# The weight stream of a hybrid decoder block in loads of 2 MB instead of 1 MB

## The chip, the cores and the metric

The kernel runs on the eight cores of one Trainium2 chip, in one launch. The metric is the device time of the slowest core, in microseconds (us); the time of a kernel is the median over its runs.

## The reference

One layer of a decoder, on 256 tokens of 1024 features, all float32:

```
h = rmsnorm(x)
b, c, h_c, q, k, v = split(h @ w_in)            # six parts of 512 columns
y_conv = b * causal_dwconv3(c * h_c)
y_attn = attention(q, k, v)                     # 8 heads of 64, one block of 256 keys, causal
x = x + concat(rmsnorm(y_conv), rmsnorm(y_attn)) @ w_out
x = x + peer(rmsnorm(x))                        # experts chosen by product keys
out = rmsnorm(x)

peer: per token and head (8 heads): q = x @ w_query; top 16 of 128 keys on each half;
      top 16 of the 256 sums; sum over the 16 experts of softmax * gelu(down . x) * up
```

## The kernel before

**Work and cores.** Each core owns 32 of the 256 tokens. It computes K and V for all 256 tokens itself and all else for its own tokens, so every core streams all the weights. No data goes between cores.

**The stream.** The weights lie in HBM in the order of use, cut into 48 units of 128 partitions x 1024 floats (0.524 MB): K units 0 to 3 (`K0`), V units 4 to 7 (`V0`), q and b units 8 to 15 (`QB0`), c and h units 16 to 23 (`CH0`), the two halves of w_out in units 24 to 27 (`ATT0`) and 28 to 31 (`CONV0`), and the query weights of two rounds in units 32 to 39 and 40 to 47 (`WQ0`). They go through `ring`, an SBUF buffer of `RING` = 20 units. SP issues the loads (L267, L273): pairs of units, 1 MB each in rows of 8192 bytes, with one semaphore for each of the ten places of a pair. The last two units of round 0 (38 and 39, `SINGLES`) come as two loads of half a MB, so that TensorE can take the first before the second has landed. TensorE uses the units in order and counts them up in `unit_used`; SP waits for that count before it loads over a used pair. Its queue also carries `x_cols` (the tokens, first of all), gains and mask behind the load of unit 4, and the keys of the two rounds, behind the load of `CONV0` and near the end.

**K and V.** K0 is multiplied in plain float32 as soon as it has landed (L695). The other K units and the V units are split in a high and a low part: ACT copies the unit rounded (`high`, L353), DVE or GpSimd subtracts (`low`, L259), and TensorE adds three products (L703 to L705 for K, L741 to L743 for V). Between K and V lie the sums of squares for the first norm (L711 to L731).

**The middle.** q and b (L680, the helper `quarters`), c and h (L761) with the attention in between, the output projection, then the query weights of round 0, the scores (L839) and on DVE the choice of experts.

**The experts.** GpSimd gathers them with indirect DMAs (L322): 32 gathers of 128 rows, 8 KB each (down and up weights), into the same ring, in ten homes of two units. A gather waits for its home and for the gather four before it, so four are under way. DVE forms the dot product with `x_wide` (L633), ACT the gelu (L433), TensorE adds up the weighted rows (L680). The last two gathers go in halves of 4 KB rows (L332, L337). Round 1's query is worked out while round 0's gathers run.

Of the kernel before, what the change touches and what calls it, by code (L numbers as in the profile page):

```python
# [6 lines left out]
P = 128  # L7
# [4 lines left out]
D = 1024  # L12
KC = D // P
# [13 lines left out]
K0, V0, QB0, CH0, ATT0, CONV0, WQ0 = 0, 4, 8, 16, 24, 28, 32  # L27
UNITS = WQ0 + ROUNDS * KC
RING = 20
SINGLES = WQ0 + KC - 2  # L30
SPLIT0 = K0 + 1
SPLITS = 3
GATHERS = ROUNDS * TOPK
HOMES = RING // 2
# [11 lines left out]
def low_by_pool(n):  # L46
    return n % 2 == 1 and n > SPLIT0


def lows(n, by_pool):  # L50

    return sum(low_by_pool(m) == by_pool for m in range(SPLIT0, n + 1))


def home(g):
# [4 lines left out]
def block_kernel(nc, all_T, stream, keys, hidden, gains, experts, out):  # L60
# [3 lines left out]
    with ctx:  # L64
        def sb(name, shape, dt=f32):
            return ctx.enter_context(nc.sbuf_tensor(name, shape, dt))

        def sem(name):
            return ctx.enter_context(nc.semaphore(name))


        ring = sb("ring", [P, RING, D])

        x_cols = sb("x_cols", [P, KC * T + COLUMNS])
# [90 lines left out]
        def bank(b, first, *shape):  # L165
# [22 lines left out]
        key_ps = [bank(6, 2 * P, 2, NKEYS), bank(7, 2 * P, 2, NKEYS)]  # L188
        end_ps, end_sum_ps = bank(2, 0, QUARTER), bank(3, 0, 1)

        loaded = [sem(f"loaded{s}") for s in range(HOMES)]
        single_loaded = [sem(f"single_loaded{i}") for i in range(2)]
        gathered = [sem(f"gathered{s}") for s in range(HOMES)]
        late_down = [sem(f"late_down{s}") for s in range(LATE)]
        late_up = [sem(f"late_up{s}") for s in range(LATE)]
# [1 line left out]
        x_loaded, mask_loaded, gains_loaded, own_turned, own_ready, out_stored = map(  # L197
            sem, ("x_loaded", "mask_loaded", "gains_loaded", "own_turned", "own_ready", "out_stored"))
        unit_used, memsets_done, iota_ready, consts_ready = map(
            sem, ("unit_used", "memsets_done", "iota_ready", "consts_ready"))  # L200
# [47 lines left out]

        def wait_unit(eng, n):

            if n in (SINGLES, SINGLES + 1):
                eng.wait_ge(single_loaded[n - SINGLES], 16)
            else:
                eng.wait_ge(loaded[n // 2 % HOMES], 16 * (n // RING + 1))

        def low(eng, n, done):

# [3 lines left out]

        @block.sync
        def _(sp):
            def load_pair(n):

                at = n % RING
                sp.dma_start(ring[:, at:at + 2, :].rearrange("p a d -> p (a d)"), stream[n // 2]  # L267
                             ).then_inc(loaded[n // 2 % HOMES], 16)

            def load_singles():  # L270

                for i in range(2):
                    sp.dma_start(ring[:, (SINGLES + i) % RING, :],  # L273
                                 stream[SINGLES // 2].rearrange("(u a) (b d) -> u (a b) d", u=2, b=2)[i]
                                 ).then_inc(single_loaded[i], 16)

            sp.dma_start(x_cols[:, :], all_T).then_inc(x_loaded, 16)
            for n in range(0, UNITS, 2):
                if n >= RING:

                    sp.wait_ge(unit_used, n - RING + 2)
                if n == SINGLES:
                    load_singles()
                else:
                    load_pair(n)
                if n == V0:
                    sp.dma_start(gains_sb[:, :], gains).then_inc(gains_loaded, 16)
                    sp.dma_start(mask[:, :, :], hidden.rearrange("p (b t) -> p b t", t=T)).then_inc(mask_loaded, 16)
                if n in (CONV0, UNITS - 4):

                    sp.wait_ge(x_summed, 1)
                    r, part = int(n != CONV0), 2 * GROUPS
                    sp.dma_start(keys_sb[:, r * part:(r + 1) * part, :],
                                 keys[r].rearrange("p (h n) -> p h n", n=NKEYS)
                                 ).then_inc(keys_loaded[r], 16)
            sp.wait_ge(result_ready, 1)
            sp.dma_start(out, result[:, :]).then_inc(out_stored, 16)
            sp.wait_ge(out_stored, 16)
# [43 lines left out]
        def _(act):  # L342
# [5 lines left out]
            def high(n):  # L348

                wait_unit(act, n)  # L350
                if n - SPLITS >= SPLIT0:
                    act.wait_ge(unit_used, n - SPLITS + 1)
                act.activation(hi[:, n % SPLITS, :], ring[:, n % RING, :], ACT.Copy).then_inc(hi_ready, 1)  # L353
# [317 lines left out]
        def _(pe):  # L671
            def wait_split(n):

                by_pool = low_by_pool(n)
                pe.wait_ge(lo_by_pool if by_pool else lo_by_dve, lows(n, by_pool))
# [9 lines left out]
            for n in range(K0, V0):  # L685
                target = k_ps[:, n - K0, :]
                if n < SPLIT0:

                    wait_unit(pe, n)
                    for k in range(KC):  # L690
                        if k % 2:
                            pe.wait_ge(h_by_act, k // 2 + 1)
                        else:
                            pe.wait_ge(h_by_dve, k // 2 + 1)
                        done = pe.matmul(target, ring[:, n % RING, k * P:(k + 1) * P], h_T[:, k, :],  # L695
                                         start=(k == 0), stop=(k == KC - 1))
                else:
                    wait_split(n)
                    for k in range(KC):
                        if n == SPLIT0 and k % (KC // 2) == 0:  # L700
                            pe.wait_ge(h_lo_ready, k // (KC // 2) + 1)
                        part = slice(k * P, (k + 1) * P)
                        pe.matmul(target, hi[:, n % SPLITS, part], h_hi[:, k, :], start=(k == 0), stop=False)  # L703
                        pe.matmul(target, hi[:, n % SPLITS, part], h_lo[:, k, :], start=False, stop=False)  # L704
                        done = pe.matmul(target, lo[:, n % SPLITS, part], h_hi[:, k, :], start=False,  # L705
                                         stop=(k == KC - 1))
                done.then_inc(unit_used, 1)
# [41 lines left out]
            for n in range(QB0, CH0):  # L749
                wait_unit(pe, n)  # L750
                k = n - QB0
                quarters(h_T[:, k, HALO:HALO + OWN], ring[:, n % RING, :], qb_ps, k == 0, k == KC - 1
                         ).then_inc(unit_used, 1)
# [201 lines left out]
```

## Time and profile before

| | |
|---|---|
| time, median of 3 runs | 194.85 us (194.7 to 194.87) |
| the profiled execution | 194.94 us |
| its span, from first to last instruction, slowest core (core 3) | 193.1 us |
| spans of the eight cores | 190.8 to 193.1 us |
| bytes moved by DMA on that core | 61.17 MB, of them 33.56 MB by the gathers |
| TensorE, VectorE, ScalarE, GpSimd busy | 53%, 45%, 20%, 26% |

The profile is of one execution, on the slowest core. Times within it count from the start of the span. An engine is called by the profile's names: PE is TensorE's multiplication, PEld its weight load, DVE is VectorE, ACT ScalarE, POOL GpSimd, SP SyncE; a q behind a name is the engine's sequencer. In lines with a digit for each slice, the digit is the busy share in tenths. Between the span and the execution's own time lie 1.84 us.

### The profile page before, as it was taken

Reading aid. Unit: us, or ns where it says so; the run is one execution under the profiler, and the core shown is the slowest. Engines: PE = TensorE matmul, PEld = TensorE weight load, DVE = VectorE, ACT = ScalarE, POOL = GpSimd, SP = SyncE. Lnnn points to the kernel's source line nnn. Section 1 sums busy time; section 2 is a strip of 40 time slices with the busy share of each in tenths; the row PEclk is TensorE's granted clock in tenths of the full one; section 3 lists DMA queues with packets and bytes.
Section 4 is the critical chain, followed back from the end, with each engine's and each line's share of the span. In section 5 each row is a group of like instructions: output and inputs, shape, how many; then the busy total and the mean of one; then the engine's idle time right before and its main releaser. Section 6 shows DMA issues by size and latency. Waiting matters only on the chain.

```text
span 193.1 us, 2111 instructions; the slowest of 8 cores (190.8 to 193.1 us)
## 1 busy us (share of the span) xinstructions
PE 101.8 (53%) x826; PEld 52.7 (27%) x826; DVE 86.1 (45%) x213; ACT 39.2 (20%) x71; POOL 49.5 (26%) x43
## 2 busy tenths in 40 slices
PE   0049999999998674590525200755144413442162
PEld 0039997874243231220101100211011100111021
DVE  1165908000024610972533698884525443453551
ACT  2177226203062031013004003010000000000031
POOL 1000540400000000260444233345435252547000
PEclk9999886998899999555765555555555555555555
DMA  5999999999999999999999999999999999999930
GB/s 138 271 304 335 346 333 338 341 344 355 324 345 347 326 347 347 343 339 292 310 336 344 334 350 334 346 350 327 336 343 344 344 343 343 339 348 308 293 156 27
DMA packets 9138, 61.17 MB, mean 317 GB/s; under 512 B 1028, under 2 KB 1156, under 8 KB 2216
## 3 DMA queue, kind: packets, MB, share of 16 engines
q0 software_dynamic: 4896, 33.56, 51.4%
q1 hardware_dynamic: 4232, 27.49, 42.8%
q8 instruction: 6, 0.10, 0.2%
q14 instruction: 4, 0.03, 0.0%
HBM read 60.91 MB, written 0.13 MB: 316 GB/s over the span
## 4 chain that ended last, share of the span: by engine, by line
DMA 64%; PE 25%; issue 4%; DVE 3%; POOL 1%; ACT 1%; SPq 0%; POOLq 0%; DVEq 0%; ACTq 0%
DMA ring<-in_experts,expert 43%; DMA ring<-in_stream 16%; DMA ring<-in_experts,late_rows 6%; PE psum L680 4%; PE psum L695 3%; PE psum L741 2%; PE psum L761 2%; PE psum L742 2%; PE psum L743 2%; PE psum L705 2%; PE psum L704 2%; PE psum L703 2%; DVE ring L633 1%; POOL ring L332 1%; PE psum L724 1%
## 5 line engine op out<-in xcount | busy, mean ns | idle before, releaser
L680 PE MATMUL psum<-ring,spread 128*32 128x256 f32 x256 | 30.3, 622 | 61.7 <-DVE spread L640 61.7
L322 POOL DMA_INDIRECT ring<-in_experts,expert x30 | 36.8, 1227 | 95.8 <-DMA ring<-in_experts,expert 46.6
L633 DVE SCALAR_TENSOR_TENSOR ring<-ring,x_wide 128x1024 f32<-128x1024 f32 x32 | 38.9, 1225 | 35.4 <-DMA ring<-in_experts,expert 34.8
L680 PEld LDWEIGHTS psum<-ring,spread 128*32 128x32 f32 x256 | 9.3, 155 | 82.1 <-DVE spread L640 75.0
L433 ACT ACTIVATE gelu<-dots,stats 128x2 f32<-128x2 f32 x16 | 4.7, 296 | 78.1 <-DVE ring L633 78.1
L680 PE MATMUL psum<-ring,ffn_T 128*32 128x256 f32 x128 | 12.2, 510 | 9.3 <-DMA ring<-in_stream 8.9
L259 POOL TENSOR_TENSOR lo<-ring,hi 128x1024 fp32r<-128x1024 f32 x3 | 7.2, 2394 | 30.1 <-ACT hi L353 30.1
L695 PE MATMUL psum<-h_T,ring 128*128 128x256 f32 x16 | 5.6, 525 | 12.1 <-DMA ring<-in_stream 12.1
L502 DVE TENSOR_REDUCE stats<-psum 128x2 f32<-128x512 f32 x1 | 0.7, 692 | 19.3 <-PE psum L781 19.3
L353 ACT ACTIVATE hi<-ring 128x1024 fp32r<-128x1024 f32 x7 | 7.4, 1052 | 8.4 <-PE psum L705 3.4
L761 PE MATMUL psum<-ring,h_T 128*64 128x512 f32 x32 | 8.4, 633 | 0.0
L680 PEld LDWEIGHTS psum<-ring,ffn_T 128*32 128x32 f32 x128 | 3.9, 131 | 16.5 <-DMA ring<-in_stream 13.3
L695 PEld LDWEIGHTS psum<-h_T,ring 128*128 128x128 f32 x16 | 4.3, 278 | 13.0 <-DMA ring<-in_stream 12.1
L703 PE MATMUL psum<-h_hi,hi 128*128 128x256 f32 x24 | 7.3, 304 | 0.0
L705 PE MATMUL psum<-h_hi,lo 128*128 128x256 f32 x24 | 7.1, 297 | 0.0
L704 PE MATMUL psum<-h_lo,hi 128*128 128x256 f32 x24 | 7.1, 297 | 0.0
L741 PE MATMUL psum<-hi,h_hi 128*128 128x512 f32 x16 | 7.0, 437 | 0.0
L742 PE MATMUL psum<-lo,h_hi 128*128 128x512 f32 x16 | 6.8, 426 | 0.0
L566 DVE MAX8 top<-psum 128x8 f32<-128x128 f32 x4 | 1.0, 290 | 12.7 <-PE psum L839 12.7
L743 PE MATMUL psum<-hi,h_lo 128*128 128x512 f32 x16 | 6.6, 414 | 0.0
L640 DVE TENSOR_TENSOR spread<-spread,gelu 128x64 f32<-128x64 f32 x16 | 3.6, 225 | 5.8 <-ACT gelu L433 5.8
L259 DVE TENSOR_TENSOR lo<-ring,hi 128x1024 fp32r<-128x1024 f32 x4 | 4.9, 1222 | 1.8 <-ACT hi L353 1.8
(158 smaller groups left out, 143.9 us busy)
## 6 DMA issues: line engine op xcount, KB each, us to landing
ring<-in_stream SPq DMA_DIRECT2D x23, 1024.0 KB, 20.7
x_cols<-in_all_T SPq DMA_DIRECT2D x1, 1038.0 KB, 8.0
squares_keys<-in_keys SPq DMA_DIRECT2D x2, 512.0 KB, 18.0
ring<-in_stream SPq DMA_DIRECT2D x2, 512.0 KB, 18.7
ring<-in_experts,expert POOLq DMA_INDIRECT x30, 11.5
out_x<-x_att SPq DMA_DIRECT2D x1, 128.0 KB, 1.7
mask<-in_hidden SPq DMA_DIRECT2D x1, 64.0 KB, 15.4
ring<-in_experts,late_rows POOLq DMA_INDIRECT x4, 10.6
```

The source lines that it names most:

```text
L259: eng.tensor_tensor(lo[:, n % SPLITS, :], ring[:, n % RING, :], hi[:, n % SPLITS, :].bitcast(f32), ALU.subtract).then_inc(done, 1)
L322: pool.indirect_dma_start(ring[:, 2 * home(g):2 * home(g) + 2, :].rearrange("p a d -> p (a d)"), None, experts, bass.IndirectOffsetOnAxis( ...
L633: dve.scalar_tensor_tensor(down_of(g), down_of(g), 1.0, x_wide[:, :, :].rearrange("p c n -> p (c n)"), ALU.mult, ALU.mult, accum_out=dots[ ...
L680: done = pe.matmul(target[c * OWN:(c + 1) * OWN, :], left, rows[:, c * QUARTER:(c + 1) * QUARTER], start=start, stop=stop)
L695: done = pe.matmul(target, ring[:, n % RING, k * P:(k + 1) * P], h_T[:, k, :], start=(k == 0), stop=(k == KC - 1))
L703: pe.matmul(target, hi[:, n % SPLITS, part], h_hi[:, k, :], start=(k == 0), stop=False)
L704: pe.matmul(target, hi[:, n % SPLITS, part], h_lo[:, k, :], start=False, stop=False)
L705: done = pe.matmul(target, lo[:, n % SPLITS, part], h_hi[:, k, :], start=False, stop=(k == KC - 1))
L741: pe.matmul(target, h_hi[:, k, part], hi[:, n % SPLITS, cols_], start=(k == 0), stop=False)
L742: pe.matmul(target, h_hi[:, k, part], lo[:, n % SPLITS, cols_], start=False, stop=False)
L743: done = pe.matmul(target, h_lo[:, k, part], hi[:, n % SPLITS, cols_], start=False, stop=(k == KC - 1))
L761: done = pe.matmul(ch_ps[i * NEAR:(i + 1) * NEAR, :], h_T[:, k, 0:NEAR], ring[:, n % RING, i * HALF_D:(i + 1) * HALF_D], start=(k == 0), s ...
```

## The change

All units up to the last four of round 0's query go in loads of four units: 2 MB, with rows of 16384 bytes. The last four of that round are loaded as two, one and one, round 1's query as two loads of four. The host lays the stream out to match. Each load has a semaphore of its own, so that `wait_unit` looks up the load that holds a unit and waits for it; a load waits until all the units that it overwrites are used.

```diff
-SINGLES = WQ0 + KC - 2
+QUERY = WQ0 + KC
+LOADS = [(n, 4) for n in range(0, QUERY - 4, 4)] + [(QUERY - 4, 2), (QUERY - 2, 1), (QUERY - 1, 1)] + [
+    (n, 4) for n in range(QUERY, UNITS, 4)]
...
+def load_of(n):
+
+    return next(i for i, (first, size) in enumerate(LOADS) if first <= n < first + size)
...
-        loaded = [sem(f"loaded{s}") for s in range(HOMES)]
-        single_loaded = [sem(f"single_loaded{i}") for i in range(2)]
+        loaded = [sem(f"loaded{i}") for i in range(len(LOADS))]
...
-            if n in (SINGLES, SINGLES + 1):
-                eng.wait_ge(single_loaded[n - SINGLES], 16)
-            else:
-                eng.wait_ge(loaded[n // 2 % HOMES], 16 * (n // RING + 1))
+            eng.wait_ge(loaded[load_of(n)], 16)
...
-            def load_pair(n):
-
+            sp.dma_start(x_cols[:, :], all_T).then_inc(x_loaded, 16)
+            for i, (n, size) in enumerate(LOADS):
+                if n + size > RING:
+
+                    sp.wait_ge(unit_used, n + size - RING)
                 at = n % RING
-                sp.dma_start(ring[:, at:at + 2, :].rearrange("p a d -> p (a d)"), stream[n // 2]
-                             ).then_inc(loaded[n // 2 % HOMES], 16)
-
-            def load_singles():
-
-                for i in range(2):
-                    sp.dma_start(ring[:, (SINGLES + i) % RING, :],
-                                 stream[SINGLES // 2].rearrange("(u a) (b d) -> u (a b) d", u=2, b=2)[i]
-                                 ).then_inc(single_loaded[i], 16)
-
-            sp.dma_start(x_cols[:, :], all_T).then_inc(x_loaded, 16)
-            for n in range(0, UNITS, 2):
-                if n >= RING:
-
-                    sp.wait_ge(unit_used, n - RING + 2)
-                if n == SINGLES:
-                    load_singles()
-                else:
-                    load_pair(n)
+                sp.dma_start(ring[:, at:at + size, :].rearrange("p a d -> p (a d)"),
+                             stream[n * P * D:(n + size) * P * D].rearrange("(p x) -> p x", p=P)
+                             ).then_inc(loaded[i], 16)
                 if n == V0:
...
-    singles = stream[SINGLES:SINGLES + 2].reshape(P, 2 * D)
-    stream = np.ascontiguousarray(stream.reshape(UNITS // 2, 2, P, D).transpose(0, 2, 1, 3)).reshape(UNITS // 2, P, 2 * D)
-    stream[SINGLES // 2] = singles
+    stream = np.concatenate([stream[n:n + size].transpose(1, 0, 2).reshape(-1) for n, size in LOADS])
```

## Rows read from the trace of the kernel before

**Rows 1.** The page: span, DMA engines over 40 slices, queues (packets, MB, share).

```profile
span 193.1 us, 2111 instructions; the slowest of 8 cores (190.8 to 193.1 us)
...
DMA  5999999999999999999999999999999999999930
...
q1 hardware_dynamic: 4232, 27.49, 42.8%
q8 instruction: 6, 0.10, 0.2%
```

**Rows 2.** The chain of waits in order of time: start, us, what.

```profile
1.18 10.90 DMA ring<-in_stream
12.12 5.60 PE psum L695 x16
...
54.98 19.29 DMA ring<-in_stream
...
82.29 12.94 DMA ring<-in_experts,expert
```

**Rows 3.** SP in order of time, two narrow stretches: start, us, instruction.

```profile
37.54 0.33 SPq L267 DMA_DIRECT2D ring<-in_stream  x1
...
43.28 0.33 SPq L267 DMA_DIRECT2D ring<-in_stream  x1
```

**Rows 4.** DMA issues of the same two stretches: KB, us to landing.

```profile
ring<-in_stream SPq DMA_DIRECT2D x1, 1024.0 KB, 13.9
...
ring<-in_stream SPq DMA_DIRECT2D x1, 1024.0 KB, 11.3
```

**Rows 5.** SP's queue from 0 to 13.5 us, then from 0 to 44.7 us.

```profile
q1 hardware_dynamic: 427, 3.17, 83.0%
...
q1 hardware_dynamic: 1924, 13.74, 94.7%
```

**Rows 6.** SP's queue from 24 to 40 us, GpSimd's from 180 to 185 us.

```profile
q1 hardware_dynamic: 738, 5.38, 99.8%
...
q0 software_dynamic: 432, 1.59, 96.9%
```

**Rows 7.** ACT in order of time from 12 us; in brackets idle time before, and releaser.

```profile
15.62 1.06 ACT L353 ACTIVATE hi<-ring 128x1024 fp32r<-128x1024 f32 x1 [2.32 <-DMA ring<-in_stream]
```

**Rows 8.** Busy time of the engines in three stretches, granted clock, DMA share, GB/s.

```profile
core 3: us, PE busy (x) PEld busy (x) DVE busy (x) ACT busy (x) POOL busy (x), PEclk, DMA share, GB/s
12.12:26.99 14.87, 14.87 (x89) 13.95 (x90) 9.46 (x8) 7.11 (x7) 4.39 (x2) 0.92 0.99 329
26.99:30.69 3.70, 3.70 (x31) 2.73 (x30) 1.62 (x1) 2.10 (x3) 0.40 (x1) 0.72 1.02 337
30.69:43.25 12.56, 12.56 (x56) 10.01 (x56) 2.67 (x4) 2.56 (x4) 2.40 (x1) 0.87 1.00 339
```

**Rows 9.** SP in order of time, the end of the span.

```profile
191.01 0.35 SPq L297 DMA_DIRECT2D out_x<-x_att  x1
```

**Rows 10.** Busy time in stretches behind that issue, columns as in rows 8.

```profile
191.40:191.80 0.40, 0.00 (x0) 0.00 (x0) 0.00 (x0) 0.00 (x0) 0.00 (x0) 0.50 0.00 0
191.80:192.20 0.40, 0.00 (x0) 0.00 (x0) 0.00 (x0) 0.00 (x0) 0.00 (x0) 0.50 0.82 284
```

**Rows 11.** SP of cores 0 and 6 from 40.5 us, in order of time.

```profile
core 0 of [0, 1, 2, 3, 4, 5, 6, 7], span 192.5 us
...
41.37 1.55 SPq L267 DMA_DIRECT2D ring<-in_stream  x2
...
core 6 of [0, 1, 2, 3, 4, 5, 6, 7], span 192.7 us
...
44.24 1.36 SPq L267 DMA_DIRECT2D ring<-in_stream  x2
```

**Rows 12.** ACT and DVE in order of time from 84 us.

```profile
86.15 1.02 ACT L438 ACTIVATE x_wide<-psum 128x1024 f32<-128x1024 f32 x1 [9.68 <-PE psum L868]
...
91.93 1.22 DVE L633 SCALAR_TENSOR_TENSOR ring<-ring,x_wide 128x1024 f32<-128x1024 f32 x1 [3.27 <-DMA ring<-in_experts,expert]
...
101.63 1.23 DVE L633 SCALAR_TENSOR_TENSOR ring<-ring,x_wide 128x1024 f32<-128x1024 f32 x1 [1.81 <-DMA ring<-in_experts,expert]
```

## The prediction

> **What bounds the kernel now.** I read the page first, for the row of the DMA engines over the span. It stands at 9 from the second slice almost to the end [rows 1]: the sixteen engines are never without work, and no slice in the middle shows a gap. Then the chain of waits, in order of time. It begins with the first weight load, runs through TensorE until the singles are issued, and from there on is DMA: the end of the stream, then the gathers back to back [rows 2]. So two things limit the kernel: the bytes, at some 340 GB/s [rows 8], and, ahead of 55 us, TensorE, which frees ring slots and so decides when SP may issue. As long as SP issues before the engines run dry, TensorE's pace costs nothing. A microsecond in which the engines stand empty is lost, because the bytes behind it do not change and every gather waits for the stream: round 0's query needs unit 39, and the experts need that query.
>
> The third view is SP's issues, with the time to landing. The load of units 24 and 25 goes out at 37.54 and that of 26 and 27 at 43.28 [rows 3]; they land at 37.54 + 13.9 = 51.4 and 43.28 + 11.3 = 54.6, 3.2 us apart [rows 4], which is the pace of the bytes. The first waits for `unit_used` >= 6, the second for >= 8, the end of the V units. How near is that to running dry? The 24 units ahead of unit 24 are 24 x 0.524 = 12.58 MB; `x_cols` is 1.063 MB, mask and gains 0.08 MB: 13.72 MB. The queue had moved 13.74 MB by 44.7 us [rows 5]. So if nothing behind unit 23 is issued, the engines are empty at about 44.7.
>
> **The change, part by part.**
>
> *The first unit comes later.* TensorE starts K0 at 12.12, when the load of units 0 and 1 has landed (1.18 + 10.90) [rows 2]. Now units 0 to 3 land as one. The bytes and their order are the same, so they land when units 2 and 3 land now: ACT's split of unit 2 waits for that load and starts at 15.62 [rows 7]. The shift is 15.6 - 12.1 = 3.5 us. Lower bound: 3.16 MB (`x_cols` and four units) had moved by 13.5 [rows 5], so at least 13.6, a shift of 1.5. I take 3.5, the landing of the very same bytes.
>
> Does the shift reach the end of V? TensorE is busy for the whole of K (14.87 of 14.87 us), of the sums (3.70 of 3.70) and of V (12.56 of 12.56) [rows 8]; there is no idle time to absorb it. ACT's splits of units 1 and 2 now start at 15.6 and 16.7, at 1.06 us each [rows 7], and lie with DVE's half of them beside K0's 5.60 us [rows 2]. So V ends 3.5 later, at 46.8. The clock is the unknown: it was granted at 0.92, 0.72 and 0.87 in the three stretches [rows 8]. V at full clock would take 12.56 x 0.87 = 10.9 us, 1.6 less; at 0.72 it would take 15.2, 2.6 more. I take 12.56, the row itself.
>
> *SP waits for more.* A load at n waited for `unit_used` >= n - 18, and now for n - 16. Units 20 to 23 go out at >= 4, the end of K: 27.0 + 3.5 = 30.5, long before the engines are dry. Units 24 to 27 go out at >= 8, the end of V: 43.28 + 3.5 = 46.78. Nothing is queued between. Behind this wait on SP stand all later loads; they need >= 12 and more, which TensorE reaches quickly. How long from issue to first byte? The output store is issued at 191.01 [rows 9]; no byte moves before 191.8, and then they do [rows 10]: 0.8 us. First bytes at 47.6. The engines are empty from 44.7 to 47.6: **2.9 us**. Today the same point is passed with the 24/25 load queued for 7 us.
>
> Either half alone would not open it: with the present start, >= 8 comes at 43.28 and the bytes at 44.1, 0.6 us in time; with the present waits and the late start, units 24 and 25 go out at 37.54 + 3.5 = 41.0, and 26 and 27 at 46.8 with first bytes at 47.6, against 44.7 + 3.1 = 47.8 for running dry. It takes both.
>
> *The other cores.* The kernel ends with its slowest core. On core 0 the load behind V goes out at 41.37, on core 6 at 44.24 [rows 11]. With the same 3.5 + 0.8 and the same 44.7, the gap is 1.0 on core 0 (192.5 -> 193.5), 2.9 on core 3 (193.1 -> 196.0) and 3.8 on core 6 (192.7 -> 196.5). The slowest would be at 196.5, **3.4 us** above 193.1.
>
> *What becomes of the rest.* Units 24 to 27 land near 47.6 + 2.1 MB / 341 GB/s + 3 us = 57; four CH units are used when the singles go out at 55.0 [rows 2], so at 58.5 in the new order, and four more come before unit 24 is read: covered. The singles keep their place, now 3 us later in the byte order. Unit 44 now lands with unit 47, so `x_wide` comes later than 86.15. The first dot starts at 91.93 and is set by its gather, the fourth at 101.63 [rows 12]. If `x_wide` came even 8 us later, DVE, at 1.2 us a dot, would have caught up by the fourth. Cover enough; without it, a late dot would delay the freeing of homes and so the gathers. Gains, mask and keys move behind one more load each, far ahead of their readers. The semaphores, 14 for 12, and 11 fewer issues (14 loads for 25) cost or save nothing: SP idles in its waits.
>
> *Rows of 16384 bytes.* 2944 rows of 8 KB become 1536, of which 1408 are of 16 KB. An 8 KB row took 99.8% x 16 x 16 us / 657 = 389 ns (5.38 MB), a 4 KB row of the late gathers 96.9% x 16 x 5 us / 388 = 200 ns (1.59 MB) [rows 6]. Two 4 KB rows cost 400, so a row's fixed part is some 11 ns: an estimate, 1408 x 11 / 16 = 1.0 us saved. The only 16 KB packets of the trace are six instruction fetches: 0.2% x 16 x 193.1 / 6 = 1.03 us each [rows 1], against 2 x 0.389 = 0.78; at that price the stream would take 1408 x 0.25 / 16 = 22 us more. They are another queue's, one at a time on one engine; the 8 KB rows of the same queue are nearest, so I take zero.
>
> The rows show the stream at 329 to 339 GB/s with the DMA share at 0.99 to 1.02 [rows 8]. The Trainium skill (HBM Reference, Specifications (TRN2)) gives each core of a pair that streams together about 358 GB/s: the memory and not the row would be the limit. By that rule the term is zero, by the row difference -1.0 us.
>
> **The sum.** Profiled execution 194.94 (span 193.1 and 1.84 around it) + 3.4 = 198.3; the execution was 0.09 above the median of 194.85, so 198.2.
>
> **The rivals.**
>
> *Larger rows and loads pay: faster.* The stream itself (units 0 to 39 up to 74 us) would run faster. For it: the fixed part above. Against it: the engines are already at full share. Price: -1.0 us, 193.8, if no gap opens. It decides only where V is so quick that the gap is under 1.0, as on core 0. A page's rule stands behind it: the Trainium skill (DMA: Bandwidth & Descriptors, Bandwidth) fits a DMA as about 2.0 us plus its bytes and advises large ones; with 11 fewer that would be an estimated 22 us. The landings 3.2 us apart show that the fixed parts already overlap here.
>
> *The engines don't run dry: no change.* With the shift at its bound of 1.5 the gap is 0.9; with V at full clock it is 1.3; with both, 0: 194.85. For it: the clock differs between cores. Against: eight cores must all be lucky.
>
> *V slower still.* At clock 0.72, the gap is 2.9 + 2.6 = 5.5: 200.4. This is the top end of my own case.
>
> *16 KB rows move slower*, as the fetches do: any part of 22 us, above 200.4.
>
> **How the numbers follow.** Gap of 1 to 5.5 us: 0.70, most likely 198.2, its own range 195.8 to 200.4. Rows pay, 193.8: 0.13. No change, 194.85: 0.11. Slower rows: 0.06. A measurement here tells about 0.2%, 0.4 us, from nothing. Faster 0.13, same 0.11, slower 0.70 + 0.06 = 0.76. The range is 194.0 to 200.4: it leaves out the slower rows and most of the faster case.
>
> **What would show it.** K0 at about 15.6 in place of 12.12; the load of units 24 to 27 issued at the end of V near 46.8; a slice near 45 to 48 us with the DMA row well under 9; unit 39's wait and all gathers some 3 us later; the same 340 GB/s elsewhere. Wrong would be: a K0 near 13.6, V ending before 44 on all cores, no gap, or a stream whose GB/s differs by over 2% from now.

## The result, and the profile after

The changed kernel takes 199.26 us (median of 4 runs, 198.68 to 199.57) against 194.81 (194.7 to 194.87): ratio 1.0225, 95% interval 1.0206 to 1.0243, slower by 4.45 us. The forecast was 198.2 within 194.0 to 200.4. Some executions run at a lower granted clock on part of the cores and take longer; they are left out where times are compared.

The page of the changed kernel, profiled in an execution of 198.68 us on core 4, its slowest: span, DMA engines over 40 slices, GB/s moved, queues. It answers to [rows 1].

```profile
span 196.8 us, 2100 instructions; the slowest of 8 cores (192.1 to 196.8 us)
...
DMA  5999999992999999999999999999999999999950
GB/s 150 276 310 331 350 320 346 353 326 83 320 280 326 340 298 366 345 334 335 338 341 345 348 338 351 343 336 355 343 321 343 298 338 323 341 350 340 306 218 27
...
q1 hardware_dynamic: 2648, 27.49, 42.6%
```

The bytes are the same 27.49 MB on SP's queue. The tenth slice, from 44.3 to 49.2 us, stands at 2, with 83 GB/s: a hole in the one resource that had none. The two slices behind it are at 320 and 280.

The chain of waits of the changed kernel, its start (start, us, what), which answers to [rows 2]:

```profile
1.18 13.67 DMA ring<-in_stream
14.89 5.80 PE psum L685 x16
```

K0 (now L685) starts at 14.89, as its load of four units has landed at 1.18 + 13.67. Before it was 12.12. Busy time in the three stretches of TensorE, to be set against [rows 8]; the line numbers of the split products are now L693 to L695 and L731 to L733:

```profile
core 4: us, PE busy (x) PEld busy (x) DVE busy (x) ACT busy (x) POOL busy (x), PEclk, DMA share, GB/s
14.89:30.10 15.21, 15.21 (x90) 14.18 (x91) 7.80 (x6) 6.85 (x6) 4.46 (x2) 0.91 1.00 337
30.10:33.90 3.80, 3.80 (x31) 2.87 (x30) 1.79 (x2) 2.30 (x4) 0.30 (x1) 0.72 1.05 349
33.90:46.32 12.42, 12.42 (x52) 9.90 (x56) 2.50 (x3) 2.34 (x4) 2.40 (x1) 0.88 0.83 294
```

TensorE is busy throughout again and its stretches are about as long as before (31.43 us in all, 31.13 before), so the late start is carried to the end of V, 46.32. There SP issues the load of units 24 to 27, which had waited for it:

```profile
46.35 0.33 SPq L273 DMA_DIRECT2D ring<-in_stream  x1
```

The engines around that issue, in stretches of 2 and 4 us:

```profile
42.00:44.00 2.00, 2.00 (x11) 1.65 (x10) 0.00 (x0) 0.00 (x0) 0.00 (x0) 1.00 0.91 360
44.00:46.00 2.00, 2.00 (x11) 1.58 (x9) 0.00 (x0) 0.00 (x0) 0.00 (x0) 1.00 0.23 98
46.00:48.00 2.00, 2.00 (x35) 1.07 (x36) 0.00 (x0) 1.27 (x2) 0.00 (x0) 1.00 0.00 0
48.00:50.00 2.00, 2.00 (x38) 1.07 (x32) 0.00 (x0) 0.02 (x1) 0.00 (x0) 1.00 0.74 262
50.00:52.00 2.00, 2.00 (x8) 0.47 (x8) 0.00 (x0) 0.89 (x3) 0.00 (x0) 0.81 1.20 360
52.00:56.00 4.00, 4.00 (x26) 1.16 (x24) 0.69 (x1) 0.03 (x2) 0.00 (x0) 0.81 0.96 262
56.00:60.00 4.00, 4.00 (x18) 1.33 (x15) 0.86 (x2) 2.87 (x6) 0.00 (x0) 0.81 0.96 311
```

The last two columns tell it. From 42 to 50 us the share falls short of full by 2 x (0.09 + 0.77 + 1.00 + 0.26) = 4.2 us. From 52 to 60 the engines are at 0.96, yet move 262 and 311 GB/s where the stream had 339 [rows 8]: 4 x 77 + 4 x 28 = 420 KB less, another 1.2 us. The two don't add up in full, as the stretch from 50 to 52 stands above full (1.20, 360 GB/s): counted in bytes, 42 to 60 us fall 1.65 MB short of 339 GB/s, which is 4.9 us.

And the same between issue and first byte, in stretches of 0.4 and 0.2 us (the profile books a packet where it starts):

```profile
48.00:48.40 0.40, 0.40 (x12) 0.26 (x8) 0.00 (x0) 0.00 (x0) 0.00 (x0) 1.00 0.00 0
...
48.40:48.60 0.20, 0.20 (x8) 0.13 (x4) 0.00 (x0) 0.00 (x0) 0.00 (x0) 1.00 0.00 0
48.60:48.80 0.20, 0.20 (x10) 0.13 (x4) 0.00 (x0) 0.00 (x0) 0.00 (x0) 1.00 2.06 655
```

The first bytes come at 48.6, 2.3 us behind the issue. [rows 9, 10] had 0.8 for the output store.

### The profile page after: what moved, and what is told of

Read it like the earlier page. It is cut to its first block, busy times and chain, and to the rows that moved or that the text cites. A ratio compares the mean times of both kernels' runs of the same rounds, so it can differ in the third digit from the quotient of the medians.

```text
span 196.8 us, 2100 instructions; the slowest of 8 cores (192.1 to 196.8 us)
## 1 busy us (share of the span) xinstructions
PE 102.9 (52%) x826; PEld 53.9 (27%) x826; DVE 85.9 (44%) x213; ACT 39.2 (20%) x71; POOL 48.5 (25%) x43
## 3 DMA queue, kind: packets, MB, share of 16 engines
q1 hardware_dynamic: 2648, 27.49, 42.6%
## 4 chain that ended last, share of the span: by engine, by line
DMA 64%; PE 28%; issue 3%; DVE 2%; ACT 1%; POOL 1%; SPq 0%; POOLq 0%; DVEq 0%
DMA ring<-in_experts,expert 41%; DMA ring<-in_stream 18%; DMA ring<-in_experts,late_rows 5%; PE psum L670 5%; PE psum L751 5%; PE psum L685 3%; PE psum L731 2%; PE psum L732 2%; PE psum L733 2%; PE psum L694 2%; PE psum L695 2%; PE psum L693 2%; DVE ring L623 1%; POOL ring L322 1%; PE psum L714 1%
## 5 line engine op out<-in xcount | busy, mean ns | idle before, releaser
L312 POOL DMA_INDIRECT ring<-in_experts,expert x30 | 36.0, 1201 | 97.2 <-DVE expert L595 43.6
L670 PE MATMUL psum<-ring,ffn_T 128*32 128x256 f32 x128 | 11.5, 499 | 8.7 <-DMA ring<-in_stream 8.3
L685 PE MATMUL psum<-h_T,ring 128*128 128x256 f32 x16 | 5.8, 540 | 14.9 <-DMA ring<-in_stream 14.9
L751 PE MATMUL psum<-ring,h_T 128*64 128x512 f32 x32 | 9.6, 712 | 0.0
L685 PEld LDWEIGHTS psum<-h_T,ring 128*128 128x128 f32 x16 | 4.5, 286 | 15.8 <-DMA ring<-in_stream 14.9
L693 PE MATMUL psum<-h_hi,hi 128*128 128x256 f32 x24 | 7.3, 305 | 0.0
L695 PE MATMUL psum<-h_hi,lo 128*128 128x256 f32 x24 | 7.1, 298 | 0.0
L731 PE MATMUL psum<-hi,h_hi 128*128 128x512 f32 x16 | 7.0, 438 | 0.0
L733 PE MATMUL psum<-hi,h_lo 128*128 128x512 f32 x16 | 6.7, 418 | 0.0
```

The source lines that it names most:

```text
L312: pool.indirect_dma_start(ring[:, 2 * home(g):2 * home(g) + 2, :].rearrange("p a d -> p (a d)"), None, experts, bass.IndirectOffsetOnAxis( ...
L670: done = pe.matmul(target[c * OWN:(c + 1) * OWN, :], left, rows[:, c * QUARTER:(c + 1) * QUARTER], start=start, stop=stop)
L731: pe.matmul(target, h_hi[:, k, part], hi[:, n % SPLITS, cols_], start=(k == 0), stop=False)
L733: done = pe.matmul(target, h_lo[:, k, part], hi[:, n % SPLITS, cols_], start=False, stop=(k == KC - 1))
L751: done = pe.matmul(ch_ps[i * NEAR:(i + 1) * NEAR, :], h_T[:, k, 0:NEAR], ring[:, n % RING, i * HALF_D:(i + 1) * HALF_D], start=(k == 0), s ...
```

## Experiments

Three sets, each against the kernel before on its own chip (195.37, 195.25 and 195.10 us). The theory: the cost is the stretch in which the DMA engines stand empty, and it takes both the late first unit and the wait for four used units to open it. The rivals: one of the two alone, or the 2 MB loads with 16 KB rows by themselves.

**The first load in two again.**

```diff
-LOADS = [(n, 4) for n in range(0, QUERY - 4, 4)] + ...
+LOADS = [(0, 2), (2, 2)] + [(n, 4) for n in range(4, QUERY - 4, 4)] + ...
```

> Only the first load of four is cut back into two of two units; all else as in the changed kernel (rows of 16 KB, waits for four units). Gap theory: K0 starts near 11 to 12 again and V ends near 43; the load of units 24 to 27 goes out there, and as the restart took about 2 us in the changed kernel, a gap of 0 to 1.5 us is left: 194.8 to 196.3. Rival, the wait for four units alone costs it: about 199. Rival, the 16 KB rows cost it: about 199, and the gap need not be there.

Measured: 196.21 us, ratio 1.0037 (1.0014 to 1.0061). Five sixths of the cost are gone, with the wait for four units and the 16 KB rows in place. The profile of its slowest core still has a small hole, as V ended at 44.0 there:

```profile
42.00:44.00 2.00, 2.00 (x12) 1.37 (x14) 0.00 (x0) 0.00 (x0) 0.00 (x0) 0.81 0.86 311
44.00:46.00 2.00, 2.00 (x33) 1.11 (x36) 0.00 (x0) 1.26 (x2) 0.00 (x0) 0.81 0.39 164
46.00:48.00 2.00, 2.00 (x36) 1.02 (x28) 0.00 (x0) 0.00 (x0) 0.00 (x0) 0.81 0.83 287
```

**The load of units 24 to 27 in two.**

```diff
-... [(n, 4) for n in range(0, QUERY - 4, 4)] + ...
+... [(n, 4) for n in range(0, ATT0, 4)] + [(ATT0, 2), (ATT0 + 2, 2)]
+    + [(n, 4) for n in range(CONV0, QUERY - 4, 4)] + ...
```

> Only the load of units 24 to 27 is cut into two of two units, so that the first of them waits for 6 used units in place of 8; the first load keeps its four. Gap theory: the first goes out near 41, in time, the second at the end of V near 46.5, just as the queue runs dry: 194.8 to 196.5. Rival, the late start alone costs it: about 199. Rival, the 16 KB rows: about 199.

Measured: 196.03 us, 1.0038 (1.0014 to 1.0063). The late start alone costs as little as the wait alone. Either cut removes most of it, so neither rival that names one half alone holds. Its slowest core over the same stretch, no hole:

```profile
42.00:44.00 2.00, 2.00 (x10) 1.65 (x10) 0.00 (x0) 0.00 (x0) 0.00 (x0) 1.00 1.02 373
44.00:46.00 2.00, 2.00 (x23) 1.23 (x25) 0.00 (x0) 0.53 (x1) 0.00 (x0) 1.00 0.90 328
46.00:48.00 2.00, 2.00 (x44) 1.23 (x40) 0.00 (x0) 0.74 (x2) 0.00 (x0) 1.00 1.10 311
```

**Both cuts.**

> Both cuts; the other loads stay at 2 MB with 16 KB rows. Gap theory: no slice near 45 us under 9, and 194.4 to 195.2, the time before; what is left over is the price of the rows and of the late unit 44. Rival, rows of 16 KB are slower: 197 or more. Rival, larger rows pay: 193.8.

Measured: 195.95 us, 1.0033 (1.0012 to 1.0054). Expected was the time before; 0.3% stay, and this is not the gap: its DMA row stands at 9 all through (one slice at 8). The single cuts, with 1.0037 and 1.0038, left no more than both together.

```profile
DMA  6999999999999999989999999999999999999910
```

**The changed kernel with rows of 8 KB.**

```diff
-  ring[:, at:at + size, :].rearrange("p a d -> p (a d)"), ....rearrange("(p x) -> p x", p=P)
+  ring[:, at:at + size, :].rearrange("p (h a) d -> p h (a d)", a=half), ....rearrange("(h p x) -> p h x", p=P, x=half * D)
```

> The changed kernel with the same loads of 2 MB and the same waits, but each load of four units as two rows of 8 KB per partition, so twice the rows. Gap theory: the same gap, 198.7 to 199.8. Rival, the 16 KB row is what is slow: between 194.8 and 197. It also shows whether the 2 us from issue to the first byte after the gap and the lower GB/s behind it belong to the rows: then the restart is back at 0.8 us and the rate at 340.

Measured: 199.11 us, 1.0209 (1.0156 to 1.0263): as slow as with 16 KB rows. Nor do the slow restart and the low rate behind it belong to the rows; its slowest core, which issued at 45.51 and moved its first bytes at 47.5:

```profile
46.80:47.20 0.40, 0.40 (x16) 0.23 (x12) 0.00 (x0) 0.05 (x1) 0.00 (x0) 1.00 0.00 0
47.20:47.60 0.40, 0.40 (x13) 0.23 (x9) 0.00 (x0) 0.00 (x0) 0.00 (x0) 1.00 0.15 20
...
52.00:56.00 4.00, 4.00 (x30) 1.18 (x28) 1.30 (x3) 1.68 (x5) 0.00 (x0) 1.00 1.00 272
```

**The gap alone, in the kernel before.** Pairs, 8 KB rows, early start; only one wait is changed.

```diff
-  sp.wait_ge(unit_used, n - RING + 2)
+  sp.wait_ge(unit_used, QB0 + 4 if n == ATT0 else n - RING + 2)
```

> The kernel before, with its pairs and 8 KB rows; only the load of units 24 and 25 waits for 12 used units in place of 6, so it goes out near 45.6 in place of 37.5, and the loads behind it as they do now. It adds the suspected cost alone. Gap theory: the engines run dry near 44.7 and the first bytes come 0.8 to 2.2 us after the issue, near 46.4 to 47.8: a gap of 1.7 to 3.1 us and a low rate for some us behind it, 2 to 4.5 us above the kernel before. Rival, the loads of 2 MB or their rows are what costs: no more than 0.5 us above it, since the bytes are needed only from 61 us on.

Measured: 195.99, 197.85 and 198.50 us in the three executions that are compared, 0.7 to 3.3 us above the kernel before (195.25, its runs at most 196.05), 2.6 in the middle. Five more took 198.67 to 199.49. So the gap alone costs time in two of the three, but how much is known only roughly here. In the profiled execution, the mild one of 195.99 us, TensorE needs units 24 and 25 from 59 us on and doesn't wait for them, so the late load delays no reader. Only its slowest core ran dry. SP issued there at 44.65:

```profile
44.00:46.00 2.00, 2.00 (x44) 1.15 (x36) 0.00 (x0) 0.09 (x1) 0.00 (x0) 1.00 0.35 147
...
45.80:46.20 0.40, 0.40 (x12) 0.04 (x4) 0.00 (x0) 0.00 (x0) 0.00 (x0) 1.00 0.00 0
46.20:46.60 0.40, 0.40 (x6) 0.20 (x4) 0.00 (x0) 0.21 (x1) 0.00 (x0) 1.00 0.19 41
46.60:46.80 0.20, 0.20 (x4) 0.00 (x0) 0.00 (x0) 0.20 (x1) 0.00 (x0) 1.00 0.88 123
```

The 41 GB/s from 46.2 us are one instruction fetch on another queue (`q8 instruction: 1`); the stream's first bytes come at 46.75, 2.1 us behind the issue.

**A first load of six units.**

```diff
-LOADS = [(n, 4) for n in range(0, QUERY - 4, 4)] + ...
+LOADS = [(0, 6), (6, 2)] + [(n, 4) for n in range(8, QUERY - 4, 4)] + ...
...
-                if n == V0:
+                if n == V0 + 2:
```

The last two lines keep gains and mask behind the load that holds the last V units.

> The changed kernel with a first load of six units (3 MB) and one of two behind it, so K0 starts another two units of bytes later, some 3.2 us; all waits as in the changed kernel. It doubles the late start. Gap theory: the engines run dry at the same 44 to 45 us, V ends near 49.5, the gap grows by about 3 us, and the time with it: 202 to 203.5. Rival, the late start is absorbed or the cost is in rows or waits alone: 199.3 as before.

Measured: 202.68 us, 1.0387 (1.0368 to 1.0406). Its slowest core starts K0 at 18.61 and issues at 50.24:

```profile
18.61 1.22 PE L685 MATMUL psum<-h_T,ring 128*128 128x256 f32 x2 [18.61 <-DMA ring<-in_stream]
...
44.00:46.00 2.00, 2.00 (x11) 1.64 (x10) 0.00 (x0) 0.00 (x0) 1.48 (x1) 1.00 0.29 123
46.00:48.00 2.00, 2.00 (x10) 1.66 (x9) 0.00 (x0) 0.00 (x0) 0.00 (x0) 1.00 0.00 0
48.00:50.00 2.00, 2.00 (x10) 1.50 (x8) 0.00 (x0) 0.00 (x0) 0.00 (x0) 1.00 0.00 0
50.00:52.00 2.00, 2.00 (x37) 1.18 (x40) 0.00 (x0) 1.27 (x2) 0.00 (x0) 1.00 0.00 0
52.00:56.00 4.00, 4.00 (x46) 1.40 (x37) 0.00 (x0) 0.92 (x3) 0.00 (x0) 1.00 0.85 291
```

The engines run dry at the same place, since the same 24 units lie ahead, and start again later. The empty time is 2 x 0.71 + 6 + 4 x 0.15 = 8.0 us against 4.2; the start is 3.7 us later. The time is 7.6 us above the kernel before on its chip, where the changed kernel was 4.45 above: 3.1 us more. Once the gap is open, a microsecond of late start cost some 0.85.

**What both cuts leave.** Four kernels and the kernel before against itself.

> Both cuts of the first set (first load and the load of units 24 to 27 in two), and the loads of four as two rows of 8 KB per partition. It asks where the 0.3% comes from that both cuts leave. If a 16 KB row makes the engines finish a load further apart, so that unit 39 lands later behind the mean of the bytes: ratio 1.000 within 0.002, and the first gather goes out some 0.8 us earlier against the bytes moved. If the late unit 44 and the round 1 loads cost it: ratio 1.003 as with both cuts.

> Both cuts, 16 KB rows, and round 1's query weights in pairs again as in the kernel before, so that unit 44 no longer waits for 47. If that late unit costs the 0.3%: ratio 1.000 within 0.002. If the 16 KB rows ahead of unit 39 cost it: 1.003.

> The kernel before, against itself: ratio 1.000, and its interval shows what a difference of 0.3% is worth on this chip. Its trace gives the same chip's spans, gaps and first gather to set the others against.

> Both cuts with 16 KB rows once more, beside the same with 8 KB rows on one chip. If the 16 KB rows are what the cuts leave: 1.003, above the other. If it was chance: the two within 0.001.

> Both cuts with 8 KB rows once more: 1.000 to 1.001 if the rows of the other are the cost, the same ratio as the other if not.

| kernel | us | ratio | 95% interval |
|---|---|---|---|
| kernel before, second set | 195.44 | 1.0004 | 0.9989 to 1.0019 |
| both cuts, 16 KB rows (first set) | 195.95 | 1.0033 | 1.0012 to 1.0054 |
| both cuts, round 1 in pairs, 16 KB rows (second set) | 196.07 | 1.0030 | 1.0012 to 1.0047 |
| both cuts, 16 KB rows (third set) | 196.22 | 1.0058 | 1.0036 to 1.0080 |
| both cuts, 8 KB rows (second set) | 195.33 | 1.0010 | 0.9992 to 1.0028 |
| both cuts, 8 KB rows (third set) | 195.57 | 1.0024 | 1.0008 to 1.0039 |

Round 1 in pairs changes nothing, so unit 44 arriving with unit 47 is not it. With 8 KB rows the ratio is lower each time, by 0.2 to 0.35%; the intervals overlap a little, so it points to the rows and doesn't prove it. The rows are not slow in themselves. SP's queue from 24 to 40 us in the changed kernel, against [rows 6]:

```profile
q1 hardware_dynamic: 382, 5.47, 99.6%
```

That is 5.47 MB for 5.38, so a 16 KB row took 99.6% x 256 / 334 = 763 ns, where two 8 KB rows took 778. How rows that are no slower could lengthen the whole stays open; so does the 0.1 to 0.24% left with 8 KB rows, which the noise of the kernel against itself nearly covers.

No version beat the kernel before. A ring of 24 units, which should also keep the engines fed, wasn't tried.

## Why the prediction held, and what it mis-sized

- *The first unit comes later*: it did. K0 at 14.89, between the bound of 13.6 and the 15.6 taken. Undoing this alone brought 1.0225 down to 1.0037.
- *The shift reaches the end of V*: TensorE had no idle time to take it up. V took 12.42 us, 12.56 before, and ended at 46.32; 46.8 was expected.
- *SP's wait for `unit_used` >= 8*: the issue followed at 46.35. Undoing this alone gave 1.0038.
- *The engines run dry at 44.7*: they thin out from 44 us, where 98 GB/s are left until 46, and from 46 nothing moves. The place holds; the queue drained over some 1.5 us.
- *0.8 us from issue to first byte*: this is the step that failed. The output store was the wrong row for the cores that decide the time. After the gap it took 2.3 us here; in the slowest cores of other kernels 2.0 (8 KB rows), 2.1 (the gap alone), about 2 (the first load in two) and 2.6 (six units). On other cores of the same executions it was 0.9 to 1.0, near the 0.8; the last section has both. So the empty time was 4.2 us where 2.9 was reckoned for this core's like and 3.8 for the worst core.
- *The same 340 GB/s elsewhere*: missed too. Behind the gap the rate was 262 to 311 GB/s for 8 us, about 1.2 us more; nothing in the sum stood for it. With the step above it more than makes up the 1 us between 198.2 and 199.26. More, because part came back: from 76 to 98 us, where the gathers start, the changed kernel moved 7.57 MB and the kernel before 7.04, some 1.6 us. The sum had no term for that either, so its nearness to 199.26 is in part luck.
- *The other cores*: reckoned were spans of 193.5, 196.0 and 196.5 us for cores 0, 3 and 6. Over the four executions they were 193.5, 195.6 and 197.3 in the middle, but core 6 alone ranged from 193.8 to 197.8, and in the profiled one core 4 ended last.
- *It takes both halves*: right in what each cut gave back. But the margin of 0.6 us for the wait alone rested on the 0.8 us; with 2 us it is gone, and cutting the first load alone left a small hole on one core.
- *Rows of 16 KB at zero*: nearly. The estimated 1.0 us saved is there in the 15 ns a row, but no time came of it, and without the gap the rows look 0.4 to 0.7 us worse. The instruction fetches' price of 1.03 us for 16 KB was no guide (0.76).
- *`x_wide` comes later, and is covered*: `x_wide` and the four dots of the changed kernel, against [rows 12]:

```profile
93.67 1.02 ACT L428 ACTIVATE x_wide<-psum 128x1024 f32<-128x1024 f32 x1 [13.24 <-PE psum L858]
...
96.20 1.23 DVE L623 SCALAR_TENSOR_TENSOR ring<-ring,x_wide 128x1024 f32<-128x1024 f32 x1
...
98.71 1.23 DVE L623 SCALAR_TENSOR_TENSOR ring<-ring,x_wide 128x1024 f32<-128x1024 f32 x1 [1.27 <-DMA ring<-in_experts,expert]
...
101.64 1.23 DVE L623 SCALAR_TENSOR_TENSOR ring<-ring,x_wide 128x1024 f32<-128x1024 f32 x1 [1.12 <-DMA ring<-in_experts,expert]
...
104.76 1.23 DVE L623 SCALAR_TENSOR_TENSOR ring<-ring,x_wide 128x1024 f32<-128x1024 f32 x1 [1.88 <-DMA ring<-in_experts,expert]
```

`x_wide` is 7.5 us later, and the first dot no longer waits for its gather; the three behind it do again.
- *The rival by the fit of 2.0 us and bytes*: the Trainium skill (DMA: Bandwidth & Descriptors, Anatomy of one DMA — SWDGE (gpsimd) path) states this fit for DMAs that GpSimd issues, and SP issues these loads. With 11 issues fewer the kernel was 4.45 us slower, and with 9 fewer and no gap (both cuts) it was no faster than before.

## What to carry to other kernels

In a kernel that is bound by DMA from start to end, ask of each change to the loads first whether the engines ever stand empty: reckon the bytes that are queued at the moment when the next issue is allowed, and leave 2 to 3 us for the restart, which took up to 2.6 us here. A larger load costs twice, once because its first part is usable only when its last part has landed, and once because it waits for more room in the ring; keep the first load small, and small loads where the ring is the tightest. Larger loads gained nothing here, where several were always under way.

## What the runs showed of the hardware

- An empty queue can start slowly, and not on every core. From issue to first byte took 0.8 us for the output store [rows 9, 10]. Behind the gap of the changed kernel it took 0.9 to 1.0 us on cores 0, 5 and 6, and 1.9 to 2.4 on cores 1, 3, 4 and 7 (core 2 never ran dry). With a first load of six units it took 0.9 to 1.0 on cores 1, 3, 4 and 7, whose spans are 198.0 to 198.6 us, and 2.1 to 2.6 on cores 0, 2, 5 and 6, with 200.6 to 201.2. In each of the pairs 0 and 1, 2 and 3, 4 and 5, 6 and 7 the quick core is the one that issued first, each by its own count of time. No run changes this alone, so that the neighbour's stream is the cause isn't shown. A quick core of the kernel with six units:

```profile
core 1 of [0, 1, 2, 3, 4, 5, 6, 7], span 198.0 us
...
49.25 0.33 SPq L273 DMA_DIRECT2D ring<-in_stream  x1
...
49.60:50.00 0.40, 0.40 (x12) 0.26 (x8) 0.00 (x0) 0.40 (x2) 0.00 (x0) 1.00 0.00 0
50.00:50.40 0.40, 0.40 (x13) 0.26 (x8) 0.00 (x0) 0.40 (x2) 0.00 (x0) 1.00 2.05 410
```

- The Trainium skill (DMA: Bandwidth & Descriptors, Latency and other measured facts) states about 0.6 us to the first byte for DMAs issued by SP. The store and the quick cores are near it, the slow restarts are not, and the measurement decides for such a gap.
- Full DMA share is not full rate. From 52 to 60 us the slowest cores stood at a share of 0.96 to 1.00 and moved 262 to 311 GB/s, with 16 KB and with 8 KB rows alike, where the kernel before moved 325 and 357. It doesn't hang on a core's own gap: core 2 of the changed kernel, which never stood empty, was low there too. Before that, while other cores stood empty, it moved over 400. That the cores share the memory would fit both; no run tests it.

```profile
48.00:50.00 2.00, 2.00 (x7) 0.55 (x6) 0.00 (x0) 0.45 (x2) 0.00 (x0) 0.81 1.06 426
...
52.00:56.00 4.00, 3.92 (x20) 1.19 (x17) 1.50 (x3) 2.90 (x6) 0.00 (x0) 1.00 1.01 315
56.00:60.00 4.00, 3.22 (x44) 1.82 (x43) 0.32 (x2) 0.85 (x2) 0.00 (x0) 1.00 1.01 320
```
